# A hybrid attention and expert layer on eight cores: a new order for the second group's tiles, the first picks and the choices

## The diff under test

The second group's scores are computed two tiles ahead, after all projection units. The first choice is taken in two pieces, the second between tiles. Ring places 0 and 1 serve picks 0 to 3: picks 0 and 1 are computed and summed ahead of the output projection of the second group, and picks 2 and 3 are gathered into the same places. The choices 1 to 3 come in four parts at successive picks, from picks 7, 14 and 20, and their query projections, and the copies of the second group's tokens, at other picks than before. The weight blocks up to the fifth after the query blocks are loaded and split without waiting for the work on key squares.

```diff
 EARLY_GATES = 5
 PICKS = STEPS * TOPK
 GROUP_PICKS = PICKS // GROUPS
-RING = 6
-FIRST_RING = 2
+FIRST_RING, LATE_RING = 2, 4
+RING = FIRST_RING + LATE_RING
+FIRST_TWICE = 2 * FIRST_RING
+AHEAD_PICKS = FIRST_RING
 EPS = 1e-6
 NEG = -1e30
 LOWEST = -3.0e38
...
@@ -335,9 +337,11 @@
         Y_BANKS, GATE_BANKS, PLE_BANK = (5, 4), (0, 1), 6
 
 
-        QUERY_AT = {1: 3, 2: 6, 3: 10}
-        CHOOSE_AT = {7: 1, 16: 2, 24: 3}
-        COPY_AT = (14, 18)
+        QUERY_AT = {1: 4, 2: 10, 3: 14}
+        CHOOSE_FROM = {1: 7, 2: 14, 3: 20}
+        CHOOSE_PARTS = 4
+        SOFT_AT = {CHOOSE_FROM[k] + CHOOSE_PARTS - 1: k for k in CHOOSE_FROM}
+        COPY_AT = (22, 24)
         LIFT_GROUP, TURN_GROUP, MEAN_GROUP = 2, 3, 4
         EMBED_BEFORE = (PICKS - 7, PICKS - 6)
         GATES_BEFORE = range(PICKS - 5, PICKS - 1)
...
 
+        def place_of(j):
+
+            return j % FIRST_RING if j < FIRST_TWICE else (j - FIRST_RING) % RING
+
+        def uses_before(j):
+            return sum(place_of(i) == place_of(j) for i in range(j))
+
+        def pick_before(j):
+            earlier = [i for i in range(j) if place_of(i) == place_of(j)]
+            return earlier[-1] if earlier else None
+
         def gathered_rows(j, first, last):
...
-                load_block(K_BLOCK + 3)
+                for b in range(K_BLOCK + 3, K_BLOCK + SPLIT_RING):
+                    load_block(b)
                 sp.wait_ge(q_ps, 1)
-                load_block(K_BLOCK + 4)
                 sp.dma_start(w_o[:], w_out.rearrange("(c p) n -> p c n", p=P)).then_inc(wo_in, 16)
-                for b in range(K_BLOCK + 5, BLOCKS):
+                for b in range(K_BLOCK + SPLIT_RING, BLOCKS):
                     load_block(b)
                     if b == K_BLOCK + 6:
                         sp.wait_ge(f_done, 1)
...
                         pool.wait_ge(proj_done, UNITS)
-                    if j == FIRST_RING:
+                    if j == FIRST_TWICE:
                         pool.wait_ge(h_ps, GROUPS)
-                    if j >= RING:
-                        pool.wait_ge(summed, j - RING + 1)
+                    if pick_before(j) is not None:
+                        pool.wait_ge(summed, pick_before(j) + 1)
                     if j < PICKS - 1:
                         nc.gpsimd.indirect_dma_start(out=gathered_rows(j, 0, 2 * D), out_offset=None, in_=experts,
                                                      in_offset=bass.IndirectOffsetOnAxis(ap=idx[:, j:j + 1], axis=0)
-                                                     ).then_inc(gathered[j % RING], 16)
+                                                     ).then_inc(gathered[place_of(j)], 16)
                 pool.wait_ge(idx_ready, STEPS + 4)
-                for part, done in enumerate((gathered[(PICKS - 1) % RING], last_out)):
+                for part, done in enumerate((gathered[place_of(PICKS - 1)], last_out)):
                     nc.gpsimd.indirect_dma_start(out=gathered_rows(PICKS - 1, part * D, (part + 1) * D),
                                                  out_offset=None, in_=experts.rearrange("e (a d) -> (e a) d", a=2),
                                                  in_offset=bass.IndirectOffsetOnAxis(ap=idx_parts[:, part:part + 1],
...
 
+                def sum_pick(j):
+                    pe.wait_ge(spread_ready, j + 1)
+                    for r in range(QUARTERS):
+                        t = nc.tensor.matmul(banks[quarter(r), Y_BANKS[j // GROUP_PICKS], 0:QUARTER_D],
+                                             spread[:, j % 2, :],
+                                             gathered_rows(j, D + r * QUARTER_D, D + (r + 1) * QUARTER_D),
+                                             start=(j % GROUP_PICKS == 0), stop=((j + 1) % GROUP_PICKS == 0))
+                    t.then_inc(summed, 1)
+
 
                 def more(u, chunks):
                     for c in chunks:
@@ -857,28 +880,33 @@
                 project_fox(0)
                 more(last_but_one, range(2, 5))
                 turn_own(0)
-                more(last_but_one, range(5, 6))
+                more(last_but_one, range(5, 8))
+                more(last, range(0, 2))
                 own_mean(0)
                 query_step(0)
-                more(last_but_one, range(6, 8))
+                more(last, range(2, 4))
                 turn_query(0)
-                more(last, range(0, 1))
+                more(last, range(4, 5))
                 query_scores(0)
+                more(last, range(5, 8))
+
+
+                tile_scores(GROUP_TILES)
                 copy_tokens(0, 0)
-                tile_scores(GROUP_TILES)
-                more(last, range(1, 3))
+                tile_scores(GROUP_TILES + 1)
                 copy_tokens(0, 1)
-                more(last, range(3, 8))
-                for s in range(GROUP_TILES, S_TILES + 2):
-                    if GROUP_TILES < s + 1 < S_TILES:
-                        tile_scores(s + 1)
-                    if s - 2 >= GROUP_TILES and pair_of(s - 2) is not None:
-                        times_values(s - 2)
-                    if s < S_TILES:
-                        turn_weights(s)
+                for s in range(GROUP_TILES, GROUP_TILES + PAIRS + 1):
+                    turn_weights(s)
+                    if s > GROUP_TILES:
+                        times_values(s - 1)
+                    if s + 2 < S_TILES:
+                        tile_scores(s + 2)
                 sub_means(1)
+                turn_weights(S_TILES - 1)
                 for s in range(GROUP_TILES + PAIRS, S_TILES):
                     times_values(s)
+                for j in range(AHEAD_PICKS):
+                    sum_pick(j)
                 project_diff(1)
                 project_fox(1)
...
                 tokens_out(0, 1)
-                expert_softmax(0)
-                for s in range(GROUP_TILES, S_TILES):
+                for s in range(GROUP_TILES, S_TILES - 1):
                     weights(s)
                 sub_squares(1)
                 sub_inverse(1)
+                weights(S_TILES - 1)
+                expert_softmax(0)
+                for j in range(AHEAD_PICKS):
+                    activate(j)
                 own_squares(1)
                 own_inverse(1)
-                for j in range(PICKS):
+                for j in range(AHEAD_PICKS, PICKS):
                     since = j - GROUP_PICKS
                     for k, at_pick in QUERY_AT.items():
                         if j == at_pick:
...
                     others = each(lambda c: nc.vector.match_replace(work[:, c, :], v16[:, c, 0:8], scores[:, k % 2, c, :],
                                                                     LOWEST), best8)
                     next8 = each(lambda c: nc.vector.max(v16[:, c, 8:16], work[:, c, :]), others)
                     each(lambda c: nc.vector.max_index(i16[:, c, 8:16], v16[:, c, 8:16], work[:, c, :]), next8)
+                    if k:
+                        yield
                     step(sums(TOPK, cand[:]))
                     phase()
                     flat = cand[:].rearrange("p a b -> p (a b)")
...
                     dve.sem_inc(soft_in, 1)
+                    if k:
+                        yield
                     decode(0 if k else 8, TOPK, TOPK)
 
                 def expert_weights(k):
...
@@ -1554,18 +1585,30 @@
                     nc.vector.tensor_scalar(spread[:, j % 2, :], ident4, act_z[:, j:j + 1], g_all[:, j:j + 1], ALU.mult,
                                             ALU.mult).then_inc(spread_ready, 1)
 
-                choose(0)
-                expert_weights(0)
+                first_choice = choose(0)
+                next(first_choice)
+                own_norm(0)
                 value_out(VF_UNIT + 2)
                 value_out(VF_UNIT + 3)
-                for s in range(GROUP_TILES, S_TILES + 2):
-                    if s < S_TILES:
-                        score_max(s)
-                    if GROUP_TILES <= s - 1 < S_TILES:
-                        weight_diag(s - 1)
-                    if GROUP_TILES <= s - 2:
-                        weights_out(s - 2)
-                diff_out(1)
+                score_max(GROUP_TILES)
+                score_max(GROUP_TILES + 1)
+                for s in range(GROUP_TILES, S_TILES):
+                    weight_diag(s)
+                    if s > GROUP_TILES:
+                        weights_out(s - 1)
+                    if s + 2 < S_TILES:
+                        score_max(s + 2)
+                    if s == GROUP_TILES + 1:
+                        for _ in first_choice:
+                            pass
+                    if s == GROUP_TILES + PAIRS:
+                        diff_out(1)
+                        expert_weights(0)
+                        for j in range(AHEAD_PICKS):
+                            expert_dot(j)
+                weights_out(S_TILES - 1)
+                for j in range(AHEAD_PICKS):
+                    expert_spread(j)
```

(50 more changed lines are left out.)

## The program it belongs to

```python
n = rms_norm(h, mix_norm)
qf, kf, vf, f_logit, qd, kd, vd = split(n @ w_in)
# 8 forgetting heads and 8 differential heads, each over all earlier keys
h = h + concat(fox, diff) @ w_out
# experts: 8 heads, top 16 of 128 x 128 product keys, per token
q = (xb @ w_query).reshape(128, 8, 2, 128)
s = einsum('thcd,hckd->thck', q, sub_keys)
top_s, top_i = top_k(s, 16)
cand_s = top_s[:, :, 0, :, None] + top_s[:, :, 1, None, :]
best_s, pos = top_k(cand_s, 16)
g = softmax(best_s)
act = gelu(einsum('td,thkd->thk', xb, expert_in[idx])) * g
h = h + einsum('thk,thkd->td', act, expert_out[idx])
gate = sigmoid(rms_norm(h, ple_norm) @ w_gate)
h = h + gate * (p @ w_proj)
```

## Baseline

| what | before |
|---|---|
| median of 3 runs | 430.75 us (430.4 to 448.23) |
| profiled execution, time | 429.82 us |
| its span, slowest core (2) | 427.7 us (cores 419.7 to 427.7) |
| granted clock of that core, mean | 0.74 |
| PE / DVE / ACT / POOL busy | 274.7 / 200.4 / 102.4 / 120.9 us |
| queue of gathers | 67.11 MB, 45.6% of 16 engines |
| queue of plain loads | 36.96 MB, 27.1% of 16 engines |
| chain that ended last | PE 42%, DMA 31%, DVE 15%, issue 8% |
| PE idle ahead of its matmuls of line 589 | 5.7 us, of which 3.2 for the low part of a weight block (POOL) |

### Profiler output for the unedited kernel

How to read it: one execution, slowest core, us unless ns; L and a number is a source line. 1 busy time by engine, 2 the same in 40 slices (tenths; PEclk the granted TensorE clock), 3 DMA queues, 4 the chain that set the end, 5 groups by cost and what they waited for, 6 DMA issues and landing times.

```text
span 427.7 us, 5152 instructions; the slowest of 8 cores (419.7 to 427.7 us)
## 1 busy us (share of the span) xinstructions
PE 274.7 (64%) x1952; PEld 156.2 (37%) x1952; DVE 200.4 (47%) x531; ACT 102.4 (24%) x235; POOL 120.9 (28%) x102
## 2 busy tenths in 40 slices
PE   5999998999797977875166175373243433333655
PEld 2777586877565544562023032010000100000222
DVE  1773456432222192233123835876944544544453
ACT  4660155555500111112000211311201400000014
POOL 3002449536500010004111023334143443433310
PEclk9999999999999895558576758555555555555599
DMA  6969899431066019508999856979999999999980
GB/s 187 268 151 327 254 316 340 168 98 51 0 196 198 2 50 319 222 0 244 327 337 339 333 198 221 341 254 334 329 310 316 336 346 342 346 338 342 341 314 25
DMA packets 20393, 104.39 MB, mean 244 GB/s; under 512 B 3417, under 2 KB 4329, under 8 KB 11666
## 3 DMA queue, kind: packets, MB, share of 16 engines
q0 software_dynamic: 9360, 67.11, 45.6%
q1 hardware_dynamic: 11010, 36.96, 27.1%
HBM read 103.79 MB, written 0.28 MB: 243 GB/s over the span
## 4 chain that ended last, share of the span: by engine, by line
PE 42%; DMA 31%; DVE 15%; issue 8%; ACT 3%; POOL 1%; SPq 0%; DVEq 0%; POOLq 0%
DMA late_ring<-in_experts,idx 18%; DMA first_ring<-in_experts,idx 9%; PE banks L724 7%; PE banks L928 4%; PE banks L582 3%; PE banks L584 3%; PE banks L583 3%; PE banks L589 3%; PE banks L593 2%; PE banks L590 2%; DMA x_sb<-in_x 2%; PE banks L681 2%; PE banks L705 2%; PE banks L602 2%; DMA w_raw<-in_w_blocks 2%
## 5 line engine op out<-in xcount | busy, mean ns | idle before, releaser
L928 PE MATMUL banks<-late_ring,spread 128*32 128x256 f32 x336 | 42.3, 593 | 70.7 <-DVE spread L1554 70.6
L532 POOL DMA_INDIRECT late_ring<-in_experts,idx x41 | 44.9, 1096 | 118.9 <-PE banks L928 79.3
L1544 DVE CUSTOM_DVE_ANT_0 late_ring<-x_dup,late_ring 128x1024 f32<-128x1024 f32 x42 | 51.4, 1224 | 54.5 <-DMA late_ring<-in_experts,idx 54.5
L928 PE MATMUL banks<-first_ring,spread 128*32 128x256 f32 x176 | 22.5, 601 | 54.2 <-DVE spread L1554 54.1
L532 POOL DMA_INDIRECT first_ring<-in_experts,idx x22 | 24.2, 1098 | 97.6 <-PE banks L928 56.7
L928 PEld LDWEIGHTS banks<-late_ring,spread 128*32 128x32 f32 x336 | 8.3, 135 | 102.4 <-DVE spread L1554 100.9
L1104 ACT ACTIVATE act_z<-z 128x1 f32<-128x1 f32 x64 | 12.5, 202 | 124.7 <-DVE z L1544 124.7
L1544 DVE CUSTOM_DVE_ANT_0 first_ring<-x_dup,first_ring 128x1024 f32<-128x1024 f32 x22 | 26.8, 1222 | 24.4 <-DMA first_ring<-in_experts,idx 24.4
L494 POOL TENSOR_TENSOR w_lo<-w_raw,w_hi 128x1024 fp32r<-128x1024 f32 x12 | 28.6, 2388 | 20.8 <-ACT w_hi L947 20.8
L589 PE MATMUL banks<-w_hi,nT 128*128 128x512 f32 x64 | 28.1, 440 | 5.7 <-POOL w_lo L494 3.2
L928 PEld LDWEIGHTS banks<-first_ring,spread 128*32 128x32 f32 x176 | 4.3, 136 | 69.3 <-DVE spread L1554 68.6
(11 more groups left out here) (203 smaller groups left out, 450.7 us busy)
## 6 DMA issues: line engine op xcount, KB each, us to landing
w_raw<-in_w_blocks SPq DMA_DIRECT2D x16, 512.0 KB, 8.3
w_query<-in_w_query SPq DMA_DIRECT2D x4, 2048.0 KB, 11.0
wq_sb<-in_w_q SPq DMA_DIRECT2D x4, 1024.0 KB, 14.1
w_o<-in_w_out SPq DMA_DIRECT2D x1, 4096.0 KB, 21.2
w_g<-in_w_gate SPq DMA_DIRECT2D x1, 4096.0 KB
x_sb<-in_x SPq DMA_DIRECT2D x3, 512.0 KB, 9.3
rel_bias<-rel_rows SPq DMA_DIRECT2D x4, 256.0 KB
sk<-in_sub_keys SPq DMA_DIRECT2D x1, 1024.0 KB, 14.3
```

Of the source, the lines that this page charges most:

```text
L532: nc.gpsimd.indirect_dma_start(out=gathered_rows(j, 0, 2 * D), out_offset=None, in_=experts, in_offset=bass.IndirectOffsetOnAxis(ap=idx[:, ...
L928: t = nc.tensor.matmul(banks[quarter(r), Y_BANKS[j // GROUP_PICKS], 0:QUARTER_D], spread[:, j % 2, :], gathered_rows(j, D + r * QUARTER_D, ...
L1544: nc.vector.tensor_tensor_reduce(out=rows_in, in0=x_dup[j // GROUP_PICKS][:], in1=rows_in, scale=1.0, scalar=0.0, op0=ALU.mult, op1=ALU.ad ...
```

## Measured

Slower: a run takes 3.7% more time than it did.

The changed kernel takes 445.87 us (median of 4 runs, 445.02 to 446.75); the kernel before 430.57 us beside it. The ratio is 1.0368, 95% interval 1.0329 to 1.0408: slower by 3.7%, where 409 us had been forecast, between 398 and 419. A run of the kernel before at 448.23 us belongs to a slower state of the chip and is left out of the ratio.

A forecast was written before the change was run, and what follows sets the result against it. Bound by TensorE's second-group attention chain, then expert-row transfer from the output projection on. 430.75 less 9 us (earlier transfer start) and 11 us (standstills) gives about 411; a possible clock rise made it 409 us, between 398 and 419.

The forecast's parts named there:

- the two early picks: Picks ahead of the output projection: given no gain, their rows being queued already; their sums cost TensorE 2 us during transfers.
- Scores two tiles ahead and the first choice in two pieces: Second group's attention: splitting the choice gives back about 3.5 us, two tiles ahead some 3 us more over six tiles.
- the two waits: TensorE idle before the second group's values are done: 3.66 us for the first weight diagonal, 1.49 us for the second.
- The earlier splits: Weight blocks split earlier: removes most of the 3.2 us for which TensorE waits for a low part.
- The choices in parts: Expert-row transfer: four parts keep the ring turning and recover about 11 of 15 us lost beside VectorE's 8 us choices.
- the first standstill: Expert-row transfer from 240 to 260 us: 242 GB/s against 344, 5.9 us lost while VectorE makes a choice in one piece.
- the second: Standstill of the expert-row transfer from 280 to 300 us: 280 GB/s against 344, 3.7 us lost during a one-piece choice.
- The other side: VectorE's pick 0 dot product awaits rows some 15 us late, delaying last attention tiles: 434 us; slower by over 2%, chance 0.03.
- A rise of the clock: Attention stretch: a denser order may lift TensorE from its granted half clock, taking a few us more off.

## Review

### Why the prediction was wrong

The kernel became 3.7% slower because two pieces of reordering put work that could not run yet ahead of work that could, on engines that take their instructions in order. Put back alone, the order of the second group's attention (with the two early picks) took the time from 1.037 to 1.008 of the kernel before (12 us); put back alone, the splits of the weight blocks took it to 1.016 (9 us). Only the choices in four parts, with their query projections and token copies at new places, gained: alone on the kernel before they gave 0.984 (6.7 us). The splits added to those choices cost 0.984 to 1.008 (10 us), much as the 9 us they gave back when taken out of the full change.

**Scores two tiles ahead and the first choice in two pieces were to save 6.5 us. This failed, and is the largest part of the loss.** The lengths of the two waits had been read rightly (3.66 and 1.49 us). The cause of the first had not: the choice ended only 0.9 us behind the last projection unit, so taking it out of the way could give back about that, and not 3.5 us. The main step that failed was to take the order on TensorE for the order of the kernel. On VectorE the diff puts the maximum of tile s + 2 ahead of the diagonal of tile s + 1, so the diagonal still waits for scores that TensorE issues only behind the transpose of tile s. The chain of scores, maximum, diagonal and transpose stays, and the product with the values, which filled part of the wait before, now stands inside it: two transposes of the later tiles start 7.1 us apart (185.2 and 192.3), where before they came every 5.2 to 6.1 us. The rest of the first choice, in the shadow of projection units before, now holds back one diagonal (6.1 us of choice in a TensorE wait of 7.6 us), and the norm, the softmax of the choice and two dot products stand ahead of the last tile (5.2 us idle). The values ended at 212.7 us instead of 192.6. With the last tile put ahead of the norm, the softmax and the dot products the time was 1.029 of the kernel before; with each diagonal on VectorE also put right behind its own maximum, and TensorE's program unchanged, it fell to 0.996. That regains all of the 3.7% and shows the cause of this part: the order on VectorE. It is more than the 12 us of the old order put back, against which it stands 5 us lower (427.0 against 432.2 us). Of those, the end of the values accounts for 1.1 us (197.2 against 198.3 us); where the rest comes from no run shows. The choice still costs a wait of 4.55 us there; no run moved it alone. The Trainium skill ("PSUM — Partial Sum Buffer", section "Engine vs sequencer instructions") states that the queues of ScalarE, VectorE and GpSimdE are strict FIFO. The trace agrees: a diagonal whose softmax was done near 173 us was made at 184.8 us, behind the choice.

**The earlier splits were to save the 3.2 us for which TensorE waited for a low part. That wait went, but the piece has the wrong sign.** Only the wait that the change removes was counted, not what the moved casts stand ahead of. ScalarE now casts blocks that have not landed before it takes the query norm (59.7 us instead of 54.1) and, with a block that lands at 73.3 us behind the 4 MB of `w_o`, before the first key norm (74.3 instead of 62.2). TensorE waits three times behind them, 9.45 us in all, and its granted clock is 0.75 instead of 1.00 from 60 to 80 us. The cost in time is 9 to 10 us. With the casts' order alone put back and the loads left early, the ratio was 1.017, the same as with both put back (1.016): it is the order on ScalarE and GpSimd, and not the loads. The traces show the block on ScalarE; the two engines were not taken apart.

**The choices in parts were to recover 11 of some 15 us of standstill.** They gave 6.7 us: the mechanism held for the first standstill and hardly for the second. The first went nearly as forecast (326 GB/s instead of 242 from 240 to 260 us, which is 4.9 us at 344 GB/s). In the next 40 us, 297 and 290 GB/s are left (294 and 280 before), which is 0.8 us: VectorE is busy 32.8 of those 40 us with dot products and the parts of two choices. That a share of busy time near 0.8 keeps the ring from refilling is a reading of these windows; no run took it apart.

**The two early picks were given nothing, and no gain from their transfers is seen.** From the end of the values to the end of the span the five kernels with them take 227.4 to 232.6 us, the two with the choices in parts and without them 229.6 and 230.3 us; no run changed the picks alone. But their dot products had a place in VectorE's queue, and with the last tile ahead of them, of the norm and of the softmax the values ended 4.2 us earlier.

**The other side had been put at 434 us, by dot products that wait for rows that land late and hold back the last tiles.** The place was nearly right and the reason wrong. The rows had landed by 185 us (from there to 200 us the transfers run at 1 GB/s), and the first dot product began at 204.9 us; what made everything late was the order on VectorE up to there, and then the norm and the softmax of the choice. The two dot products did stand ahead of the last tile, but as 2.3 us of work and not as a wait for rows.

**A rise of the clock was named as a bonus.** It does not come in the changed kernel (0.54 over the stretch, 0.56 before), in which TensorE idles 21.0 us instead of 8.5. It comes with the diagonals put early on VectorE (0.69).

### What to carry to other kernels

To run work ahead on one engine, check each engine's own order: work counts as ahead only if its consumer does not stand behind the next producer's wait. Before moving an instruction forward in an in-order queue, ask when its input arrives and what stands behind it; a cast that waits for a transfer holds every norm behind it. A long piece of work in the shadow of another stage can cost next to nothing; measure what covers it before splitting it, since the same first choice was covered by projection units before and exposed after.

### What was not expected of the hardware

With each diagonal made right behind its own maximum, TensorE ran without a wait from 169.65 us, and its granted clock went from 0.59 (169 to 175 us) to 1.00 (175 to 180 us, busy 5.00 of 5.00 us). From the first transpose to the last the kernel before stays at 0.50 with waits of 0.49 to 1.49 us between tiles, busy 22.78 of 26.40 us, and so does the changed kernel with waits of 1.49 us and more. The same eight matmuls took 1.94 and 1.00 us. It fell back to 0.50 behind 4.55 us of idleness. So the short waits cost more than their length: of the 12.8 us by which the stretch became shorter when the diagonals were put early (49.8 to 37.1 us), 7.7 us are idle time, and 5.1 us are the same 200 matmuls taking less time, at a mean granted clock of 0.69 instead of 0.54.

By contrast, in the changed kernel the picks' sums run at 0.50 from 320 to 400 us, where TensorE is busy only 6.9 to 8.2 of every 20 us and the DMA engines 98 to 100% of the time at 337 to 347 GB/s. By these figures the transfers set the pace there and the low clock costs nothing; no run raised it.
